# A decoder trunk with expert retrieval: token blocks grouped 1 + 3 instead of 2 + 2

**Profile.** The page is one execution under the profiler, slowest core; times in us unless marked ns, Lnnn a source line. Parts: engine busy times, 40 slices in busy tenths (PEclk is TensorE's granted clock), DMA queues, the critical chain, the costliest instruction groups (busy, mean ns, idle before and its releaser), DMA issues.

```text
span 1876.3 us, 16659 instructions
## 1 busy us (share of the span) xinstructions
PE 1296.2 (69%) x4534; PEld 834.8 (44%) x4534; DVE 1307.4 (70%) x2774; ACT 400.5 (21%) x1029; POOL 1008.4 (54%) x1030
## 2 busy tenths in 40 slices
PE   7799899846568768789688896477556554344433
PEld 6588778724235334466456564243332222111111
DVE  1202312488888886777876877789779999977776
ACT  4422211211112324322212312112112210000201
POOL 0000000076663666766676773677667777777773
PEclk9899899978788879899899998787787777777777
DMA  6232232399987989999999999999989999999997
GB/s 222 86 139 112 90 112 90 138 400 388 341 305 267 344 330 400 419 385 421 420 406 420 420 421 376 378 376 420 355 334 379 405 398 387 419 420 420 419 420 300
DMA packets 166284, 623.10 MB, mean 332 GB/s; under 512 B 23216, under 2 KB 23472, under 8 KB 157232
## 3 DMA queue, kind: packets, MB, share of 16 engines
q0 software_dynamic: 147744, 537.99, 72.4%
q1 hardware_dynamic: 18448, 84.06, 11.8%
HBM read 619.88 MB, written 2.10 MB: 331 GB/s over the span
## 4 chain that ended last, share of the span: by engine, by line
PE 40%; DVE 39%; DMA 8%; issue 6%; ACT 4%; POOL 4%; POOLq 0%; DVEq 0%; ACTq 0%; SPq 0%
DVE rows L1246 13%; PE psum L517 13%; PE psum L581 6%; PE psum L595 6%; DVE kv_space L1246 4%; PE psum L717 4%; DVE h_sb L1261 4%; DMA rows<-in_u_experts,expert 3%; POOL rows L1577 2%; DMA rows<-in_v_experts,expert 2%; PE psum L546 2%; PE psum L611 2%; PE psum L620 2%; DVE xkv_space L1246 1%; DVE psum L1261 1%
## 5 line engine op out<-in xcount | busy, mean ns | idle before, releaser
L1577 POOL DMA_INDIRECT rows<-in_u_experts,expert x346 | 347.0, 1003 | 574.4 <-DVE expert L1351 402.3
L517 PE MATMUL psum<-rows,diag 128*128 128x512 f32 x812 | 405.9, 649 | 272.6 <-ACT diag L933 264.2
L1246 DVE CUSTOM_DVE_ANT_0 rows<-rows,psum 128x1024 f32<-128x1024 f32 x346 | 406.0, 1217 | 15.1 <-DMA rows<-in_u_experts,expert 11.6
L1577 POOL DMA_INDIRECT rows<-in_v_experts,expert x339 | 328.0, 967 | 147.2 <-issue 75.9
L517 PEld LDWEIGHTS psum<-rows,diag 128*128 128x128 f32 x812 | 163.6, 208 | 482.5 <-issue 247.8
L517 PE MATMUL psum<-kv_space,diag 128*128 128x512 f32 x236 | 122.5, 665 | 100.4 <-ACT diag L933 97.6
L595 PE MATMUL psum<-a_t,w_ring 128*128 128x256 f32 x768 | 174.9, 388 | 4.5 <-DVE a_t L1209 4.5
L595 PEld LDWEIGHTS psum<-a_t,w_ring 128*128 128x128 f32 x768 | 149.2, 195 | 30.3 <-issue 9.8
L581 PE MATMUL psum<-w_ring,a_t 128*128 128x256 f32 (+1 forms) x704 | 150.3, 374 | 0.9 <-DVE a_t L1209 0.6
L581 PEld LDWEIGHTS psum<-w_ring,a_t 128*128 128x128 f32 x704 | 131.1, 192 | 21.4 <-issue 4.9
L1261 DVE SCALAR_TENSOR_TENSOR h_sb<-rows,pick_w,h_sb 128x1024 f32<-128x1024 f32 x99 | 127.3, 1285 | 4.8 <-DMA rows<-in_v_experts,expert 0.8
(11 more groups left out here) (161 smaller groups left out, 1643.9 us busy)
## 6 DMA issues: line engine op xcount, KB each, us to landing
w_ring<-in_w SPq DMA_DIRECT2D x70, 1024.0 KB, 7.2
rows<-in_u_experts,expert POOLq DMA_INDIRECT x346, 7.0
rows<-in_v_experts,expert POOLq DMA_INDIRECT x339, 7.6
w_ring<-in_w SPq DMA_DIRECT2D x4, 576.0 KB, 4.6
h_sb<-in_x SPq DMA_DIRECT2D x4, 512.0 KB, 6.0
out<-h_sb SPq DMA_DIRECT2D x4, 512.0 KB, 6.9
kv_space<-in_v_experts,expert POOLq DMA_INDIRECT x105, 8.2
kv_space<-in_u_experts,expert POOLq DMA_INDIRECT x99, 7.4
```

The lines of the kernel that those rows point to most:

```text
L517: ins = pe.matmul(banks[SUM_BANK + i][:, :], diag[:, (turn_no - 1) % DIAGS, :], ring[s][:, i * 512:(i + 1) * 512], start=start, stop=stop)
L1246: nc.vector.tensor_tensor_reduce(out=ring[s], in0=ring[s], in1=t_psum, scale=1.0, scalar=0.0, op0=ALU.mult, op1=ALU.add, accum_out=dots[:, ...
L1577: nc.gpsimd.indirect_dma_start(ring[s], None, table[0], bass.IndirectOffsetOnAxis(ap=expert[:, head, k:k + 1], axis=0)).then_inc(row_in[s] ...
```

**Old kernel.**

| | before |
|---|---|
| median of 3 runs | 1878.86 us |
| the profiled execution | 1878.29 us, span 1876.3 us |
| TensorE (PE) busy | 1296.2 us, 69% |
| VectorE (DVE) busy | 1307.4 us, 70% |
| ScalarE (ACT) busy | 400.5 us, 21% |
| GpSimd (POOL) busy | 1008.4 us, 54% |
| DMA moved | 623.10 MB, of that 537.99 MB by GpSimd's gathers |
| mean over the span | 332 GB/s |

**Task.**

```python
q = (t @ w_pq).reshape(T, PEER_HEADS, 2, PEER_DKEY // 2)             # 512 tokens, 8 heads
s = jnp.einsum('thpd,pkd->thpk', q, sub_keys)                        # 2 x 128 keys
top_s, top_i = lax.top_k(s, PEER_TOPK)                               # 16 of each
cand = top_s[:, :, 0, :, None] + top_s[:, :, 1, None, :]
best_s, best_c = lax.top_k(cand.reshape(T, PEER_HEADS, 256), PEER_TOPK)
expert = i1 * PEER_KEYS + i2                                         # one of 16384
gate = jax.nn.softmax(best_s, axis=-1)
u = u_experts[eb]                                                    # rows of 1024 floats
act = jax.nn.gelu(jnp.einsum('thkd,td->thk', u, tb), approximate=False)
w = gb * act
return jnp.einsum('thk,thkd->td', w, v_experts[eb])
```

**Modification.** Block 0 forms the first group alone, blocks 1 to 3 the second. The shares of TensorE in the v rows become 5 of 16 in block 0, 11 in blocks 1 and 2, 8 in block 3. The heads of the last group that are spread over its key choice go from 8 to 16. The weight ring has 3 slots instead of 4, the row ring 14 instead of 13, and the spaces that join or leave the row ring do so at earlier row numbers. Buffers of the trunk are laid over others to make room for three blocks.

```diff
-GROUPS = ((0, 1), (2, 3))
+GROUPS = ((0,), (1, 2, 3))
-W_SLOTS = 4
-ROWS = 13
-X_UNTIL = 300
-KV_FROM = 280
-XKV_FROM = 471
+W_SLOTS = 3
+MEM_FIRST = 1 if len(GROUPS[0]) == 1 else 2
+ROWS = 14
+X_UNTIL = 130
+KV_FROM = 146
+XKV_FROM = 262
-PE_SHARE = (11,11,11,11,11,11,11,8,8,8,8,8,8,8,8,11,11,11,11,11,11,11,11,11,8,8,8,8,8,8,8,8)
+PE_SHARE = (5,5,5,5,5,5,5,5,11,11,11,11,11,11,11,11,11,11,11,11,11,11,11,11,8,8,8,8,8,8,8,8)
-EARLY = 8
+EARLY = 16
-SCRATCH = 3840
+SCRATCH = 1920
-SHARES = {"mp": 1.3, "pre": 2.0, "mla": 1.6, "ret": 2.0, "gap": 1.5, "add": 2.6, "x": 2.0, "choose": 1.1, "late": 2.0}
+SHARES = {"mp": 1.3, "pre": 2.0, "mla": 1.6, "ret": 2.0, "gap": 1.5, "add": 2.6, "x": 2.0, "choose": 1.1, "late": 2.0, "later": 7.6}
...
-             + ["gap"] + ["x"] * (XH * nb) + ["gap"] + ["add"] * 4 + ["gap"] * 2 + ["choose"] * (4 * PH))
-    return kinds + ["late"] * PH if g == len(GROUPS) - 1 else kinds
+             + ["gap"] + ["x"] * (XH * nb) + ["gap"] + ["add"] * 4 + ["gap"] * 2 + ["choose"] * ((nb + 2) * PH))
+    return kinds + ["late"] * (PH * (nb - 2)) + ["later"] * PH if g == len(GROUPS) - 1 else kinds
...
-        mp = cut(GMAX, QR + KVR + ROPE)
-        lora_t = cut(5, P)
+        mp = mix[:, :, D - (QR + KVR + ROPE):]
+        lora_t = probs[:, 1:3, :].rearrange("p a b -> p (a b)")[:, 0:5 * P].rearrange("p (c n) -> p c n", c=5)
...
-                    if g == 0:
-                        memory_product(j)
+                    if g == 0 and j == 0:
+                        for n in range(MEM_FIRST):
+                            memory_product(n)
...
-                    choose_keys(h, blocks[1], 1 + h)
-                    hook(g)
-            for _ in range(PH):
+                    for b in blocks[1:]:
+                        choose_keys(h, b, key_slot(h, b))
+                        hook(g)
+            for _ in range(PH * (len(GROUPS[-1]) - 1)):
                 hook(len(GROUPS) - 1)
```

More of the change, by code:

```diff
@@ L117, in chunk_list @@
         memory = [(g, kind, h) for h in range(XH) for kind in ("xk", "xv")] if g == 0 else []
-        out += memory[:1] + [(g, "uq", 0), (g, "uq", 1), (g, "ukv", 0)] + memory[1:]
+        out += memory[:MEM_FIRST] + [(g, "uq", 0), (g, "uq", 1), (g, "ukv", 0)] + memory[MEM_FIRST:]
         for h in range(RH):
@@ L179, in nth @@
     return items * blocks[0] + item * len(blocks) + b - blocks[0] + 1
-SHARES = {"mp": 1.3, "pre": 2.0, "mla": 1.6, "ret": 2.0, "gap": 1.5, "add": 2.6, "x": 2.0, "choose": 1.1, "late": 2.0}
+SHARES = {"mp": 1.3, "pre": 2.0, "mla": 1.6, "ret": 2.0, "gap": 1.5, "add": 2.6, "x": 2.0, "choose": 1.1, "late": 2.0, "later": 7.6}
 LATE = (0, 1, 2, 3, 5, 7, 9, 11)
-assert all(len(g) == 2 for g in GROUPS)
+assert all(len(g) <= 2 for g in GROUPS[:-1])
 def row_spaces():
@@ L247, in places_of, with share @@
     kinds = (["mp"] * 3 + (["pre"] * 2 + ["mla"] * H) * nb + ["ret"] * (RH * nb) + ["gap"] * 3 + ["add"] * 4
-             + ["gap"] + ["x"] * (XH * nb) + ["gap"] + ["add"] * 4 + ["gap"] * 2 + ["choose"] * (4 * PH))
-    return kinds + ["late"] * PH if g == len(GROUPS) - 1 else kinds
+             + ["gap"] + ["x"] * (XH * nb) + ["gap"] + ["add"] * 4 + ["gap"] * 2 + ["choose"] * ((nb + 2) * PH))
+    return kinds + ["late"] * (PH * (nb - 2)) + ["later"] * PH if g == len(GROUPS) - 1 else kinds
 def step_plan():
-    places = [[(g, i, SHARES[kind]) for i, kind in enumerate(places_of(g))] for g in range(len(GROUPS))]
+    def share(g, kind):
+        return SHARES[kind] * (len(GROUPS[g]) / 2 if kind in ("mp", "add") else 1)
+    places = [[(g, i, share(g, kind)) for i, kind in enumerate(places_of(g))] for g in range(len(GROUPS))]
     starts = [places_of(g).index("choose") + 3 for g in range(len(GROUPS))]
@@ L282, in late_plan, with key_slot @@
     last = len(GROUPS) - 1
-    out = {(g + 1, i): (h, GROUPS[g][1]) for g in range(last) for h, i in enumerate(LATE)}
+    out = {(g + 1, i): (h, GROUPS[g][1]) for g in range(last) if len(GROUPS[g]) == 2 for h, i in enumerate(LATE)}
     first = places_of(last).index("late")
-    out.update({(last, first + h): (h, GROUPS[last][1]) for h in range(PH)})
+    out.update({(last, first + j * PH + h): (h, b) for j, b in enumerate(GROUPS[last][1:]) for h in range(PH)})
     return out
+def key_slot(h, b):
+    blocks = next(g for g in GROUPS if b in g)
+    j = b - blocks[0]
+    return 1 + h + PH * (j - 1) if j else 0
 class Signal:
@@ L377, in cut @@
                                 **dict(zip(names, shape)))
-        mp = cut(GMAX, QR + KVR + ROPE)
-        lora_t = cut(5, P)
+        mp = mix[:, :, D - (QR + KVR + ROPE):]
+        lora_t = probs[:, 1:3, :].rearrange("p a b -> p (a b)")[:, 0:5 * P].rearrange("p (c n) -> p c n", c=5)
         k_cat = cut(H, QK)
         q_cat = cut(H, QK)
-        q_t = scratch[:, GMAX * (QR + KVR + ROPE):][:, 0:H * P].rearrange("p (h n) -> p h n", h=H)
+        q_t = scratch[:, 0:H * P].rearrange("p (h n) -> p h n", h=H)
         rot_a, rot_b = probs_t[:, 0, 0:256], probs_t[:, 1, 0:256]
@@ L391, in build_trunk @@
         ret_in = cut(3, 4 * RD)
[L392 to L395, removed]
         ret_gate = cut(3, RD)
+        flat = probs[:, :, :].rearrange("p a b -> p (a b)")
+        ret_qk = flat[:, 0:6 * RD].rearrange("p (a b) -> p a b", a=3)
+        ret_s = flat[:, 6 * RD:8 * RD].rearrange("p (a b) -> p a b", a=2)
+        ret_kz = flat[:, 8 * RD:10 * RD].rearrange("p (a b) -> p a b", a=2)
+        ret_qk_t = probs_t[:, :, 256:512]
         at[0] = 0
         xq_t = cut(2, 2, GMAX * P)
[L400 to L404, removed]
+        rest = probs_t[:, 0, 0:2 * KEYS].rearrange("p (a b) -> p a b", a=2)
+        square = flat[:, 0:D]
+        key_s = sb("key_s", [P, 1 + PH * (GMAX - 1), 2, TOPK])
+        key_i = sb("key_i", [P, 1 + PH * (GMAX - 1), 2, TOPK], U32)
         hit = sb("hit", [P, 2, TOPK, TOPK])
@@ L692, in _ @@
                             turn_over(tl, lambda c: probs[:, i % (LAG + 1), c * P:(c + 1) * P], b + 1)
-                        if g == 0 and b == blocks[-1] and h < 2 * XH - 2:
-                            memory_product(h + 2)
+                        if g == 0 and b == blocks[-1] and h < 2 * XH - MEM_FIRST:
+                            memory_product(h + MEM_FIRST)
                         if h > LAG:
@@ L1012, in _ @@
                          lora_std)
-                    if g == 0:
-                        empty_memory(j)
+                    if g == 0 and j == 0:
+                        for n in range(MEM_FIRST):
+                            empty_memory(n)
                     for i, n in ((0, 3), (1, 2)):
@@ L1055, in _ @@
                             empty(tl, probs_t[:, i % 2, 0:(b + 1) * P], tl.ap[:, 0:(b + 1) * P])
-                        if g == 0 and b == blocks[-1] and h < 2 * XH - 2:
-                            empty_memory(h + 2)
+                        if g == 0 and b == blocks[-1] and h < 2 * XH - MEM_FIRST:
+                            empty_memory(h + MEM_FIRST)
                         if h < H:
@@ L1150, in _ @@
                         gates(h - 1, blocks[0])
-                        for _ in range(3):
+                        for _ in range(nb + 1):
                             hook(g)
-            for _ in range(PH):
+            for _ in range(PH * (len(GROUPS[-1]) - 1)):
                 hook(len(GROUPS) - 1)
@@ L1275, in hook @@
                     h, b = late[(g, place[0])]
-                    choose_pairs(h, b, 1 + h)
+                    choose_pairs(h, b, key_slot(h, b))
                 place[0] = place[0] + 1 if (g, place[0] + 1) in plan else 0
@@ L1525, in heads @@
                 for n in range(first, last):
+                    if n % PH == 0:
+                        expert_tokens(n // PH)
                     for step in range(HEAD_STEPS):
                         expert_step(n, n // PH, step)
-            expert_tokens(NBLK - 1)
             heads(loop_from, FINAL_FROM)
```

**Effect.** Run time went up by 6.5%.

The changed kernel takes 2002.61 us (median of 4 runs, 1997.66 to 2011.35) against 1880.19 us for the kernel before beside it: a ratio of 1.0652, interval 1.0631 to 1.0672. The profiled execution has a span of 2002.3 us against 1876.3.

What follows compares the result with a forecast made beforehand. Once gathers run, the gather rate was taken to bound the kernel mostly, except during key choice. Second group's key choice from 817 us, plus 736 as before, 320 for eight more heads and 10 for key choices: 1883 us, range 1825 to 1930.

Steps and rivals of the forecast that it cites:

- The early start: First part of the kernel: one block less saves about 120 us, so first scores come near 240 us instead of 363.
- Key choice of block 0: After the first scores: choosing eight heads instead of sixteen takes some 97 us where it took 222.
- the length of the second trunk: Second trunk, from near 337 us: 416 us of TensorE at 87% busy lasts 480 us, to 817.
- 416 us of TensorE: Second trunk's TensorE work: three blocks 330 us, longer attention 16, 35 v rows 70.
- 87%: TensorE's busy share in the first part, taken over for the second trunk to make 416 us last 480.
- one block costs 110: Second trunk: TensorE's 452 us busy before, less 232 for about 116 v rows, shared by two blocks.
- longer attention: Second trunk: a term of 16 us of TensorE on top of three blocks' 330 us.
- The v rows: Second trunk: 35 v rows by diagonal take 70 us of TensorE.
- the kernel lives at the gather rate once gathers run: Whole kernel after gathers start: it mostly lives at the gather rate, except in the stretches of key choice.
- The part behind the second group's scores: From 817 us to the end: 736 us as before, 320 for eight more heads, 10 for eight more key choices.
- about eight heads: Tail of the kernel before: its last 326 us stood for about eight heads, giving 320 us for eight more.
- The way to a faster end that was named: Second trunk: three blocks fill each other's waits, it takes 440 us, key choice loses less to VectorE; end near 1835 us.

**Why the prediction was wrong.**

The forecast was 1883 us in a range of 1825 to 1930; 2002.61 was measured. The main cause of the loss is that blocks 1 to 3 in one group make a second trunk of 577 us, as long as the two-block one before (575 us), while under it there are only block 0's rows to gather: 242 instead of 395 GB/s, which is 140 MB instead of 227 MB, weights included. The eight heads that are missing then run behind it. From the second group's first scores to the end it takes 1075 us instead of 717.

- The early start was right: first scores were forecast near 240 us and came at 245.9. Key choice of block 0 was put at 97 us and took 104, or 115 if it ends with the second trunk's first product.
- The step that failed is the length of the second trunk: "416 us of TensorE" at 87% busy, hence 480 us. It was 480 us of TensorE at 83% busy, hence 577. Of the total miss of 120 us this is 97. By the forecast's own 87%, the 64 us too few of TensorE's work are 74 of the 97; the rest is the busy share.
- Why the work was too small: "one block costs 110" was had by taking 232 us of v rows from the 452 us that TensorE was busy in the old second trunk, and halving. The trace gives 203 to 205 us for those v rows, and the stretch had been cut too short at both ends. From its first product by w_in at 577 us to the second group's scores at 1160, TensorE is busy 479 us, 274 of them not for v rows, which is 137 for a block. Three of those are 411. In the new trunk, from its first product on, 416 of 478 us are not for v rows, so the 16 that the forecast added for longer attention come to 4 or 5. The v rows were put at 70 and took 63. An estimate by remainder takes over every error of what is taken off, and multiplies it here by three blocks instead of two.
- Why the busy share was too high: 87% is that of the first trunk, which has no expert steps in it. The old second trunk itself, in the stretch that the forecast used, shows 452 of 555 us, 81%.
- That TensorE's work is most of what this trunk waits for was right. With two products of the second trunk calculated twice, TensorE was busy 84 us more and the end came 84 us later in the profiled executions. With TensorE's share of block 0's v rows back at 11 of 16, the kernel ran 2043.48 us: the new share of 5 is a gain within this grouping, and not the cause of the loss. Without any expert steps the last 527 us of that trunk still took 447 in a single run. TensorE's busy share alone leaves open whether its idle time can take up more work. In the new trunk, at 83%, it took up next to nothing of the doubled products; in the old one, at 82%, a quarter of them. The Trainium skill, page "Perfetto Trace Analysis", section "Identifying the Most-Contended Engine", holds matmul busy time no good measure of how near a kernel is to what TensorE can do; the doubled products are what settled it here.
- The picture that the kernel lives at the gather rate once gathers run was wrong for the old second trunk. With 57 us more of TensorE in it, that trunk grew by 41 us and the kernel by 42, although its queues had shown 410 to 420 GB/s where those products run. A limit by the gathers alone would have covered them.
- The part behind the second group's scores was forecast as 736 us in the old kernel, 320 for eight more heads and 10 for eight more key choices: 1066 us against 1075. The sum is close because two errors cancel. The old part is 717 us and not 736, since its scores come at 1160 and not at 1140. The eight heads and key choices cost 359 us and not 330. The 326 us of the old tail that stood for "about eight heads" hold 240 gathers, where eight heads have 256; at that pace eight heads take 348 us, an estimate, and with the 10 for key choices 358.
- The way to a faster end that was named, a trunk of 440 us, was far off: even bare, 447 us were left without the trunk's first 50 us.

The new buffers, three weight slots and fourteen row spaces alone, in the old grouping, took 1880.5 us, ratio 0.9993 to the kernel before; they cost nothing. The ring openings and the sixteen early heads went with the grouping and were not tried apart.

In each grouping the time behind the second group's first scores hardly moves (us, profiled executions):

| kernel | first scores of second group | end of span | between |
|---|---|---|---|
| changed | 926.8 | 2002.3 | 1075.5 |
| changed, TensorE's share of block 0's v rows 11 instead of 5 | 958.0 | 2038.8 | 1080.8 |
| changed, two products doubled | 1006.6 | 2086.0 | 1079.4 |
| changed, no expert steps in the trunk | 1039.2 | 2113.7 | 1074.5 |
| before | 1159.6 | 1876.3 | 716.7 |
| before, two products doubled | 1206.4 | 1923.2 | 716.8 |

The end is when the second group's scores begin, plus a time that goes with the number of heads left. Before, 16 heads are left, which are 512 gathers of 0.524 MB in 717 us; after, 24 heads, 768 gathers in 1075 us. Both are 1.40 us a gather, or 375 GB/s of gathers. In the last 775 us of the changed kernel the DMA queues are busy 0.98 to 1.00. That makes the queues the likely limit there; VectorE is busy 80% of the 1075 us (82% of the 717 before), and no run tried the two apart. The change brings these scores forward by 233 us and adds 359 us behind them.

**What to carry to other kernels.**

When a stream of gathers depends on a choice that compute has to make first, splitting off a small first group helps only if its rows fill the queues until the next choice: compare the bytes available with the length of the stretch that they must cover. Here block 0 has 134 MB of rows, which at the 395 GB/s of the old trunk last 340 us (an estimate), and the stretch from its key choice to the next scores is 681 us. Price that stretch from the instructions that it is made of, by line, rather than by a remainder, and take its edges from a recorded instruction. Then ask how much later the next choice may come before the rows pushed behind it, about 45 us a head here with its key choice, cost more than the early start brought.

**What the runs showed of the hardware.**

Queues that show as full need not hide more work on TensorE. In the old second trunk, stages at 410 to 420 GB/s took 57 us more of matmuls, and the kernel became 42 us longer.

The most that the queues moved was 420 to 421 GB/s, in whole slices of 47 to 53 us, with rows of 4 KB and one core at work. The Trainium skill, page "DMA: Bandwidth & Descriptors", section "Where 436 GB/s comes from", puts the ports' ceiling at 435 GB/s and says that for loads from HBM a limit of about 358 GB/s for a core binds first; the section before it, "Measured (HBM→SBUF, 128 partitions, SWDGE, issued from GpSimd)", has 425 GB/s measured with the pair's other core idle. The traces stay under the first figure and well above the second, near the page's own measurement; for one core at work the measurement decides, and no run here has two.

With the rows of block 0 nearly all gathered ahead of the second trunk, the profile shows 420 GB/s in slices 7 to 9, of 52.8 us each, and at most 102 GB/s in slices 13 to 20, in the trunk, where hardly more than weights are loaded:

```profile
GB/s 257 120 179 160 169 407 420 420 420 406 353 253 0 60 80 80 80 60 80 102 405 367 358 365 283 384 396 318 402 401 401 406 398 405 420 420 420 420 420 309
```
